# Filler products in two of the router's waits: 16-bit over all columns, or 32-bit over quarters of the columns

## What was changed

Identity, ones and triangle now lie side by side in one tile, `three`, of 128 x 384 float32. A new filler, `keep_warm_columns(n, shared)`, writes n groups of float32 products to bank 7. A group has one product of 384 columns on each of the first three quarters of TensorE's columns (32 weight columns each). On the fourth quarter it has one such product, or (`shared`) three of 128 columns. Between the tiles of operand 9 stand three even groups in place of eleven `keep_warm` products; ahead of the wait for "chosen" stand sixteen uneven (`shared`) groups in place of eight. The other fillers stay.

```diff
-        ident = sb("ident", [P, P])
-        ones_tri = sb("ones_tri", [P, 2 * P])
+        three = sb("three", [P, 3 * P])
+        ident = three[:, 0:P]
+        ones_tri = three[:, P:3 * P]
...
+            def keep_warm_columns(n, shared):
+
+                for _ in range(n):
+                    for c_ in range(3):
+                        mm(psum[32 * c_:32 * c_ + 32, 7, 0:3 * P], three[:, 32 * c_:32 * c_ + 32], three[:], start=True, stop=True)
+                    if shared:
+                        for u in range(3):
+                            mm(psum[96:P, 7, u * P:(u + 1) * P], three[:, 32 * u:32 * u + 32], three[:, 2 * P:], start=(u == 0), stop=True,
+                               skip_group_check=True)
+                    else:
+                        mm(psum[96:P, 7, 0:3 * P], three[:, 96:P], three[:], start=True, stop=True)
+
...
                         if between:
                             between()
-                        keep_warm(BETWEEN[m], 3 if m == 8 else 7)
+                        if m == 9:
+                            keep_warm_columns(3, False)
+                        else:
+                            keep_warm(BETWEEN[m], 3 if m == 8 else 7)
...
                 m.then_inc(S("logits_turned"), 1)
-                keep_warm(WARM[0])
+                keep_warm_columns(16, True)
                 pe.wait_ge(S("chosen"), 1)
```

## The computation

```python
def moe_swiglu(x, router_w, router_b, w_gate_up, w_down):
    xf = x.reshape(-1, D)
    logits = jnp.einsum('td,de->te', xf, router_w, preferred_element_type=F32) + router_b.astype(F32)
    top_v, top_i = lax.top_k(logits, TOP_K)            # 2 of 8 experts
    gates = jax.nn.softmax(top_v, axis=-1)
    combine = jnp.sum(gates[..., None] * jax.nn.one_hot(top_i, N_EXPERTS, dtype=F32), axis=1)
    y = jnp.zeros(xf.shape, F32)
    for e in range(N_EXPERTS):
        y = y + combine[:, e:e + 1] * swiglu(xf, w_gate_up[e], w_down[e]).astype(F32)
    return y
```

## Where the time went without the edit

| what | value |
|---|---|
| median of three runs | 1796.78 us |
| span of the profiled execution | 1796.4 us |
| PE busy | 1766.9 us (98%) |
| DVE busy | 1377.1 us (77%) |
| ACT busy | 1101.7 us (61%) |
| share of PE in the chain that ended last | 90% |
| DMA, mean over the span | 277 GB/s |
| filler products on `ones_tri` (L2315), all waits | 7.6 us busy, 33 weight loads |

### Its profile

The page is one execution under the profiler, slowest core; times in us unless marked ns, Lnnn a source line. Parts: engine busy times, 40 slices in busy tenths (PEclk is TensorE's granted clock), DMA queues, the critical chain, the costliest instruction groups (busy, mean ns, idle before and its releaser), DMA issues.

```text
span 1796.4 us, 23383 instructions
## 1 busy us (share of the span) xinstructions
PE 1766.9 (98%) x9479; PEld 1482.2 (83%) x9483; DVE 1377.1 (77%) x1227; ACT 1101.7 (61%) x982; POOL 75.1 (4%) x95
## 2 busy tenths in 40 slices
PE   8999999999999999999999999999999999999997
PEld 6979998887999877778788888888888888888886
DVE  4877884478555475789888888888888888988986
ACT  5556563564444255376677776767776767677663
POOL 2200000300000001000000000000000000000100
PEclk8999999999999999999999999999999999999999
DMA  7435556432654552289999999999999999999991
GB/s 263 165 136 198 194 166 241 154 130 105 217 183 165 206 197 95 71 329 373 341 399 357 365 397 349 378 381 345 397 377 344 399 357 366 389 342 394 402 346 53
DMA packets 250481, 496.93 MB, mean 277 GB/s; under 512 B 10630, under 2 KB 15818, under 8 KB 250368
## 3 DMA queue, kind: packets, MB, share of 16 engines
q1 hardware_dynamic: 244992, 477.30, 73.0%
q0 software_dynamic: 4944, 16.50, 2.5%
q10 hardware_dynamic: 432, 1.57, 0.2%
HBM read 489.56 MB, written 5.78 MB: 276 GB/s over the span
## 4 chain that ended last, share of the span: by engine, by line
PE 90%; DVE 6%; issue 1%; ACT 1%; DVEq 1%; DMA 0%; ACTq 0%; SPq 0%
PE psum L2901 17%; PE psum L2903 17%; PE psum L2902 17%; PE psum L2287 6%; PE psum L2290 5%; PE psum L2289 5%; PE psum L2153 5%; PE psum L2155 5%; PE psum L2154 5%; PE psum L2310 3%; DVE w_lo L1866 1%; PE psum L2184 1%; DVE w_lo L1245 1%; DMA w_raw<-in_w_in 0%; DVE x L1357 0%
## 5 line engine op out<-in xcount | busy, mean ns | idle before, releaser
L662 ACT ACTIVATE w_hi<-w_raw 128x2048 fp32r<-128x2048 f32 (+1 forms) x357 | 642.4, 1835 | 96.6 <-PE psum L2155 57.6
L1866 DVE TENSOR_TENSOR w_lo<-w_raw,w_hi 128x2048 fp32r<-128x2048 f32 (+1 forms) x236 | 507.0, 2188 | 72.6 <-ACT w_hi L662 72.4
L2901 PE MATMUL psum<-w_hi,xg_hi 128*128 128x512 f32 x892 | 356.5, 400 | 1.1 <-DVE w_lo L1866 1.1
L2903 PE MATMUL psum<-w_hi,xg_lo 128*128 128x512 f32 x892 | 352.5, 395 | 0.0
L2902 PE MATMUL psum<-w_lo,xg_hi 128*128 128x512 f32 x892 | 352.3, 395 | 0.0
L1245 DVE TENSOR_TENSOR w_lo<-w_raw,w_hi 128x2048 fp32r<-128x2048 f32 (+3 forms) x119 | 262.3, 2230 | 111.9 <-ACT w_hi L662 109.8
L1866 DVE TENSOR_TENSOR w_lo<-raw_more,w_hi 128x2048 fp32r<-128x2048 f32 (+1 forms) x116 | 250.1, 2195 | 35.5 <-ACT w_hi L662 35.3
L2287 PE MATMUL psum<-xt_hi,w_hi 128*128 128x256 f32 (+2 forms) x880 | 249.1, 283 | 0.7 <-DVE w_lo L1245 0.7
L2290 PE MATMUL psum<-xt_hi,w_lo 128*128 128x256 f32 (+2 forms) x880 | 248.0, 282 | 0.0
L2289 PE MATMUL psum<-xt_lo,w_hi 128*128 128x256 f32 (+2 forms) x880 | 248.0, 282 | 0.0
L662 ACT ACTIVATE w_hi<-raw_more 128x2048 fp32r<-128x2048 f32 (+1 forms) x118 | 210.5, 1824 | 16.1 <-PE psum L2903 12.6
(11 more groups left out here) (446 smaller groups left out, 2097.1 us busy)
## 6 DMA issues: line engine op xcount, KB each, us to landing
w_raw<-in_moe_w_gate_up SPq DMA_DIRECT2D x150, 1024.0 KB, 8.7
raw_more<-in_moe_w_gate_up SPq DMA_DIRECT2D x74, 1024.0 KB, 8.5
w_raw<-in_moe_w_down SPq DMA_DIRECT2D x64, 1024.0 KB, 7.5
raw_more<-in_moe_w_down SPq DMA_DIRECT2D x32, 1024.0 KB, 7.3
w_raw<-in_w_up SPq DMA_DIRECT2D x22, 1024.0 KB, 5.4
w_raw<-in_ffn_w_gate_up SPq DMA_DIRECT2D x22, 1024.0 KB, 5.6
w_raw<-in_w_in SPq DMA_DIRECT2D x12, 1024.0 KB, 5.5
w_raw<-in_ab_w_in SPq DMA_DIRECT2D x12, 1024.0 KB, 5.4
```

The lines of the kernel that those rows point to most:

```text
L662: return act.activation(o, i, func, **kw)
L1866: TT(w_lo[:, at, 0:n], raw(slot, n), w_hi[:, at, 0:n].bitcast(F32), ALU.subtract).then_inc(S("lo_ready"), 1)
L2901: mm(o, hi[:, q, :], wh, start=(q == first), stop=False)
L2903: m = mm(o, lo[:, q, :], wh, start=False, stop=(q == last))
```

## Forecast, written ahead of the run

TensorE was taken to set the end, passing lost time on through the experts. Second-wait delay of 8.1 us, at most 0.2 us returned, gave 8 us, taken as 9.5 us over 1796.8 us: 1806.3 us, range 1803.5 to 1819 us.

## Timing with the edit

The kernel needs nearly the same time, 0.47% more.

With the change the kernel took 1806.06 us (median of four runs, 1804.63 to 1806.45) against 1796.74 us for the kernel before (four runs, 1796.47 to 1798.74). The ratio is 1.0047, with a 95% interval of 1.0031 to 1.0063: slower by 9.3 us, or by 5.6 to 11.3 us over the interval.

The account below looks back on a forecast made before the run.

Parts of the forecast that it names:

- the mis-sized term: Second wait: an upward tail for weight loads between the small products and imperfect overlap, taking 8 us to 9.5 us.
- The main cause: Second wait: sixteen groups take 10.2 us against 2.15 us of room, so TensorE reaches the rank products 8.1 us late.
- The price of a group: New filler in both waits: with four quarters fully overlapped, a group costs 384 columns, 0.64 us; with no overlap 2.56 us.
- The less favourable reading: New filler: each product's two records keep their order, a group costs 1.3 to 1.5 us; rank products 20 us late.
- The first wait: Before the transposes of tile 1: three groups, 1.9 us, fit inside 4.06 us and cost nothing.
- The clock: Second wait: the granted clock is already 1.00, the full 2.4 GHz, so there is no clock to win back.
- What comes back: Behind the second wait: VectorE's second low half, 1.2 us, is done earlier, returning some 0.2 us at most.
- The sum: Whole kernel: the delay from the second wait, which the experts can't catch up, comes to 8 us.
- the padded figure: Whole kernel: 9.5 us slower, taken from 8 us with a tail upward for weight loads and imperfect overlap.

## Looking back

### Why the prediction was right

The prediction was 1806.3 us, and the kernel took 1806.06 us. The mechanism was right, and that the number is so close is in part luck, as the mis-sized term below shows.

**The main cause.** In the second of the two waits, between the transposed logits and the choice of the experts, TensorE has room for 2.15 us of filler. The sixteen new groups occupy it for 10.61 us, and since its queue is in order, the products that form the ranks start 8.46 us late; all that follows up to the end of the experts runs at TensorE's pace and makes up almost nothing of it (the experts take 977.46 us before the change and 977.37 us after). With only the second wait changed the kernel took 1805.06 us, with only the first changed 1796.87 us, beside 1797.05 us before (22 runs); and with three groups in place of sixteen, which fit, it took 1797.28 us.

**The price of a group.** The prediction took it from float32 products over the full array, 1.67 ns a column, and from products over column halves that overlapped in the trace, and got 0.64 us for a group whose four quarters overlap fully. It measured 0.66 us (10.61 us for sixteen). The less favourable reading that it kept in its range, that the two records of each product hold their order and a group costs 1.3 to 1.5 us, did not occur: the four quarters' records start together, pass by pass, 0.32 us apart. With one product per group, all on one quarter, the filler still took 10.44 us and the kernel 1804.47 us, so three of four quarters come almost free.

The Trainium skill says in "TensorE: Matmul & The Clock Gate", section "Measured speedup vs the span model", that products on different tiles of the array take the time of one plus about 4 ns for each further tile. The trace agrees that the further tiles cost little: the four quarters' records of a pass start within 0.02 us of each other (758.68 and 758.70). Over the 32 passes of the second wait the other three quarters added 0.17 us (10.61 us against 10.44 us), and an estimate from that section's 4 ns would be 0.38 us.

**The first wait.** In the wait between the transposes of the two tiles, the prediction held that three groups, 1.9 us, vanish in 4.06 us. Counted from the first new product the room was 3.86 us (758.68 to 762.54), and they did vanish: the transposes behind them still waited 1.72 us for VectorE, and the stretch from the transposes of tile 0 to those of tile 1 is 5.27 us after and 5.26 us before.

**The clock.** It predicted no gain, since the granted clock was already 1.00 in the second wait. It is 1.00 in the wait after the change too, and over the experts it is 1.00 before, with three groups and with sixteen.

**What comes back.** The prediction allowed 0.2 us at most for VectorE's low half of the second tile, which is now done while it waits. Ranks to first expert product take 5.52 us after (778.20 to 783.72) and 5.61 us before, so 0.09 us came back there, and as much again over the whole of the experts.

**The term that was mis-sized.** The sum was 8 us, and the prediction added 1.5 us "for weight loads between the small products and for imperfect overlap". The trace shows little of that: 10.61 us against 10.24 us, 0.37 us. The weight loads of 0.11 us each lie under the running products: a pass of 384 columns with one load takes 0.326 us on one quarter, and three records of 128 columns with three loads take 0.328 us on the fourth. What the change does in the trace is 8.46 us less the 0.18 us that came back, 8.3 us. The traces of the whole change and of the first wait alone, in both of which the clock stayed up to the end, differ by 8.4 us in their spans (1803.9 and 1795.5 us), of which 0.2 us stood ahead of both waits (757.27 and 757.06). That the measured 9.3 us sits near the padded figure is most likely chance of the runs, whose medians scatter by about a microsecond: the 22 runs of the kernel before lie between 1795.75 and 1798.91 us, the second wait alone gave 8.0 us and sixteen products on one quarter 7.4 us, with 8.47 and 8.29 us longer filler in their traces. The size of the effect is about 8.3 us, as the sum nearly had it.

### What to carry to other kernels

Filler in a wait was free here up to the wait's end (three groups, 1.9 us) and cost one for one beyond it (sixteen groups, 8.46 us late), since the queue is in order and its engine sets the pace of what follows; measure the room as the distance from the first filler to the instruction behind it, in a trace in which that instruction still waits for the other engine, and divide by the price of one filler group. Price products on column quarters by the columns streamed through the busiest quarter, at both passes of a float32 product: here 384 columns cost 0.65 us with one quarter at work and 0.66 us with four. And where the granted clock already reads full in a wait and behind it, as here, there is no clock for another kind of filler to win.

### What the runs showed of the hardware that was not expected

The quarters overlap even where one has three small products for one large product on the others: a pass takes 0.32 to 0.33 us with four records (even groups) and with six (uneven ones).

Behind the pause of 2.0 to 2.6 us after the last expert, TensorE's clock fell in three of six traces and stayed at 1.00 in the others. The length of the pause does not tell them apart: it fell after 2.60 us (before), 2.38 us (three groups) and 2.04 us (second wait alone), and stayed after 1.96 us (the change), 2.06 us (first wait alone) and 2.45 us (one quarter). While it is down, products of 512 columns start 0.43 us apart in place of 0.23 us, as the kernel before shows in its timeline:

```profile
1756.93 0.63 PE L2153 MATMUL psum<-w_hi,ppt_hi 128*128 128x512 f32 x1
...
1757.36 0.63 PE L2154 MATMUL psum<-w_lo,ppt_hi 128*128 128x512 f32 x1
...
1760.48 0.39 PE L2153 MATMUL psum<-w_hi,ppt_hi 128*128 128x512 f32 x1
1760.71 0.40 PE L2154 MATMUL psum<-w_lo,ppt_hi 128*128 128x512 f32 x1
```

Seven products at the lower pace cost 1.4 us (7 x 0.2), part of which a wait behind them takes up (1.65 us in the kernel before, 2.32 us with the first wait alone changed, where the clock stayed). What is left is 0.8 us: from the last group of products ahead of the pause to the end of the span, less the pause, it is 41.5 to 41.7 us in the three traces in which the clock fell, and 40.8 to 40.9 us in the other three. The stretch ahead of the router's waits moves by more: it ended anywhere from 755.85 to 757.33 us in the six traces. Both are larger than any effect of the first wait. What decides whether the clock falls there was not tried.
